# The first two output-projection tiles of four mixers computed together, in two halves

**Profile.** How to read it: one execution, slowest core, us unless ns; L and a number is a source line. 1 busy time by engine, 2 the same in 40 slices (tenths; PEclk the granted TensorE clock), 3 DMA queues, 4 the chain that set the end, 5 groups by cost and what they waited for, 6 DMA issues and landing times.

```text
span 1473.8 us, 25107 instructions
## 1 busy us (share of the span) xinstructions
PE 1359.4 (92%) x10580; PEld 1298.7 (88%) x10580; DVE 962.1 (65%) x1630; ACT 658.8 (45%) x1062; POOL 23.0 (2%) x48
## 2 busy tenths in 40 slices
PE   2899799999989999999999989999999898999996
PEld 1888699999978888999988879999998787899996
DVE  5567867886576677666566576666556655666654
ACT  1434345444444445444344554544444454544442
POOL 0000000000000000000000000000000000000000
PEclk9888699999999999999999999999999999999999
DMA  9836436767546553554534323454453332255451
GB/s 385 302 129 257 172 115 241 273 242 256 203 154 232 200 201 115 185 187 142 195 138 157 116 86 115 154 189 163 174 198 141 103 117 88 109 201 176 152 194 52
DMA packets 41197, 258.26 MB, mean 175 GB/s; under 512 B 4587, under 2 KB 6795, under 8 KB 16508
## 3 DMA queue, kind: packets, MB, share of 16 engines
q1 hardware_dynamic: 34320, 211.53, 40.1%
q0 software_dynamic: 5856, 42.21, 7.7%
q10 hardware_dynamic: 908, 2.91, 0.5%
HBM read 255.29 MB, written 1.08 MB: 174 GB/s over the span
## 4 chain that ended last, share of the span: by engine, by line
PE 73%; DVE 14%; ACT 7%; issue 4%; DMA 2%; DVEq 0%; ACTq 0%
PE bank L572 21%; PE bank L574 20%; PE bank L573 20%; PE bank L577 10%; DVE t L1534 6%; ACT t L1095 3%; DVE t L1564 3%; DVE t L1537 2%; DMA t<-wall 1%; DVE t L1815 1%; PE bank L814 1%; ACT t L1104 1%; DMA t<-crow 1%; ACT t L1236 1%; PE bank L784 1%
## 5 line engine op out<-in xcount | busy, mean ns | idle before, releaser
L572 PE MATMUL bank<-t 128*128 128x256 f32 (+2 forms) x2928 | 839.7, 287 | 21.3 <-DVE t L1534 12.0
L574 PE MATMUL bank<-t 128*128 128x256 f32 (+2 forms) x2928 | 831.9, 284 | 0.0
L573 PE MATMUL bank<-t 128*128 128x256 f32 (+2 forms) x2928 | 830.8, 284 | 0.0
L1534 DVE TENSOR_TENSOR t<-t 128x256 f32<-128x256 f32 (+7 forms) x583 | 579.4, 1007 | 225.5 <-ACT t L1095 173.9
L572 PEld LDWEIGHTS bank<-t 128*128 128x128 f32 x2928 | 558.6, 191 | 30.7 <-issue 23.5
L573 PEld LDWEIGHTS bank<-t 128*128 128x128 f32 x2928 | 559.6, 191 | 0.7
L574 PEld LDWEIGHTS bank<-t 128*128 128x128 f32 x2928 | 558.5, 191 | 0.3
L1095 ACT ACTIVATE t<-t 128x2048 fp32r<-128x2048 f32 (+3 forms) x213 | 364.5, 1713 | 50.5 <-PE bank L574 46.2
L577 PE MATMUL bank<-t 128*128 128x256 f32 (+11 forms) x1594 | 266.3, 336 | 64.5 <-DMA t<-consts 24.4
L577 PEld LDWEIGHTS bank<-t 128*128 128x128 f32 (+4 forms) x1594 | 211.7, 195 | 100.0 <-issue 25.5
L1104 ACT ACTIVATE t<-t 128x256 fp32r<-128x256 f32 (+1 forms) x138 | 60.1, 436 | 281.7 <-DVE t L1534 150.7
(11 more groups left out here) (81 smaller groups left out, 257.7 us busy)
## 6 DMA issues: line engine op xcount, KB each, us to landing
t<-wall SPq DMA_DIRECT2D x150, 1024.0 KB, 4.8
t<-wall SPq DMA_DIRECT2D x64, 704.0 KB, 4.1
t<-wall POOLq DMA_DIRECT2D x40, 1024.0 KB, 5.8
t<-wall SPq DMA_DIRECT2D x6, 512.0 KB, 3.7
t<-scratch SPq DMA_DIRECT2D x1, 2048.0 KB, 9.5
t<-wall SPq DMA_DIRECT2D x2, 576.0 KB, 3.7
t<-xin ACTq DMA_DIRECT2D x1, 1024.0 KB, 9.6
out<-t SPq DMA_DIRECT2D x1, 1024.0 KB, 3.9
```

Source lines behind the costliest of these rows:

```text
L572: e.matmul(out, lh, rh, start=first, stop=False, skip_group_check=True)
L573: e.matmul(out, lh, rl, start=False, stop=False, skip_group_check=True)
L574: return e.matmul(out, ll, rh, start=False, stop=last, skip_group_check=True)
L1534: return e.tensor_tensor(out, a, b, op)
```

**Old kernel.**

| | before |
|---|---|
| median of 3 runs | 1479.05 us |
| profiled execution, its own time | 1475.52 us |
| its span | 1473.8 us |
| TensorE matmul busy | 1359.4 us (92%) |
| VectorE busy | 962.1 us (65%) |
| ScalarE busy | 658.8 us (45%) |
| chain that ended last, TensorE's share | 73% |
| granted clock, 875 to 880 us / 880 to 885 / 885 to 890 (end of the first hybrid) | 0.98 / 0.50 / 0.84 |
| granted clock, 175 to 180 us / 180 to 185 (end of the first mixer) | 0.50 / 0.65 |

**Reference program.**

```python
# layer 0: mixer_ab (three attention branches and a windowed attention with sinks)
# layer 1: mixer_cd (attention and a stick-breaking attention)
# second block, layers 0 and 1:
    a_out = rmsnorm(dilated_attention(aq, ak, av).reshape(B, S, ATTN_WIDTH), attn_out_norm)
    g_out = o * jax.nn.silu(gr)                      # o: gated linear attention, normalized
    mixed = jnp.concatenate([a_out, g_out], axis=-1)
    return mixed @ w_out
...
        m = hybrid_mixer(rmsnorm(h, mix_pre_norm[l]), ...)
        h = h + rmsnorm(m, mix_post_norm[l])
        f = swiglu_2(rmsnorm(h, ffn_pre_norm[l]), w_gate[l], w_up[l], w_down[l])
        h = h + rmsnorm(f, ffn_post_norm[l])
```

**Change tried.** A generator `out_first` on TensorE takes output tiles 0 and 1 together, chunk by chunk: 12 multiplications for each chunk of the mixer's output. Its first four chunks are part of the fill in the first two mixers, and stand ahead of the last transposes in the hybrids; the last four follow those. `quicker` takes a generator's steps two at a time from a given turn on. In the first two mixers the transposes of chunks 0 to 3 move into the fill too, and the filler multiplications (`filled`) beside their last weave go. Banks are given by `OUT_BANK`. VectorE reads the four blocks of tiles 0 and 1 one after another when tile 1 has ended, then sums their squares, and only then goes on to the splits for tile 3 and for the first feed-forward tile; ScalarE's order is changed alike. Before, each tile's two reads and sums stood between one split and the next.

```diff
@@ -186,6 +186,7 @@
 STEP0 = [0, 24, 32, 40]
 DECAY_FILL = (0, 2, 4, 6, 8, 10, 11)
 STICK_OUT = (0, 2, 1, 3)
+OUT_BANK = ((2, 3, 0, 1), (2, 7, 0, 4), (2, 3, 0, 1), (2, 3, 0, 1))
 
 
 def numbers(tiles):
...
@@ -554,6 +555,14 @@
                     next(f, None)
                 going = next(main, 0) is None
 
+        def quicker(gen, after, by=2):
+
+            for n in itertools.count():
+                for _ in range(by if n >= after else 1):
+                    if next(gen, gen) is gen:
+                        return
+                yield
+
         def exp_ln_tables(e):
             e.add_instruction(mybir.InstLoadActFuncSet(
                 name=e.bass.get_next_instruction_name(), ins=[], outs=[], act_func_set_id=EXP_LN_SET))
...
@@ -685,19 +694,35 @@
                     rel[b] = [(s_take, TAKEN[m, "M", n0 + n, 1])]
                     yield
 
-            def out_proj(s, m, ks=range(KC)):
-                for t in range(4):
+            def out_first(s, m, ks):
+
+                two = []
+                for t in range(2):
                     k, h, l = split_tile("T")
-                    b = t % 4
+                    b = OUT_BANK[m][t]
                     claim(b)
                     q.wait_ge(s_lo, k + 1)
-                    two = (b, 5 if t == 3 else b)
-                    claim(two[1])
-                    parts = [(128, 1024 * c, banks[two[c]][:, 256 * c:256 * c + 256]) for c in range(2)]
-                    if t == 0:
-                        blocks2_first(parts, h, l, lambda kc: (s_ol, 8 * m + list(ks).index(kc) + 1), ks)
-                    else:
-                        blocks2(parts, h, l)
+                    rel[b] = [(s_y, 8 * s + 2 * t + 2)]
+                    two.append((b, h, l))
+                for n, kc in enumerate(ks):
+                    q.wait_ge(s_ol, 8 * m + n + 1)
+                    for b, h, l in two:
+                        for c in range(2):
+                            a = slice(1024 * c + kc * 128, 1024 * c + kc * 128 + 128)
+                            t = mm3(banks[b][:, 256 * c:256 * c + 256], h[:, a], l[:, a], HH[:, kc, :], HL[:, kc, :],
+                                    n == 0 and c == 0, n == KC - 1)
+                            if n == KC - 1:
+                                t.then_inc(s_grp, 1)
+                    yield
+
+            def out_proj(s, m):
+                for t in (2, 3):
+                    k, h, l = split_tile("T")
+                    two = (OUT_BANK[m][t], 5 if t == 3 else OUT_BANK[m][t])
+                    for b in two:
+                        claim(b)
+                    q.wait_ge(s_lo, k + 1)
+                    blocks2([(128, 1024 * c, banks[two[c]][:, 256 * c:256 * c + 256]) for c in range(2)], h, l)
                     for c in range(2):
                         rel[two[c]] = [(s_y, 8 * s + 2 * t + c + 1 if t == 3 else 8 * s + 2 * t + 2)]
                 stat_sum(2 * s + 1)
...
@@ -905,11 +930,16 @@
                     yield from compress()
                     yield from proj_T(0, AB_T[AB_Q:], AB_Q, (2, 3))
                     yield from compressed()
-
+                    yield from transposed(0, range(4), (2, 3))
+                    for _ in range(4):
+                        next(early)
+                        yield
+
+                early = out_first(s, 0, range(KC))
                 f = fill()
-                weave(attend(ab_steps(), 0), filled(f, 2))
+                weave(attend(ab_steps(), 0), quicker(f, 18))
                 drain(f)
-                drain(transposed(0))
+                drain(transposed(0, range(4, 8), (4, 5, 6, 7), 4), early)
                 out_proj(s, 0)
 
             def mixer_cd(s):
...
@@ -968,12 +998,16 @@
                     yield from proj_M(1, CD_M[1:2], 1, (2,))
                     yield from proj_T(1, CD_T[CD_Q + 2:], CD_Q + 2, (2,))
                     yield from proj_M(1, CD_M[2:], 2, (2,))
-
+                    yield from quicker(transposed(1, range(4), (7, 2)), 0, 2)
+                    for _ in range(4):
+                        next(early)
+                        yield
+
+                early = out_first(s, 1, (0, 1, 2, 3) + tuple(4 + c for c in STICK_OUT))
                 f = fill()
-                weave(stick(), filled(f, 2))
-                drain(f)
-                drain(transposed(1, range(4), (4, 5, 6, 2)))
-                out_proj(s, 1, (0, 1, 2, 3) + tuple(4 + c for c in STICK_OUT))
+                weave(stick(), f)
+                drain(f, early)
+                out_proj(s, 1)
 
             def hybrid(s, layer):
                 m = 2 + layer
...
@@ -1048,8 +1082,11 @@
                 f = fill2()
                 weave_before(attend(hy_steps(m), m), filled(f, 2))
                 drain(f)
-                drain(transposed(m, range(4), n0=4))
-                out_proj(s, m, (4, 5, 6, 7, 0, 1, 2, 3))
+                early = out_first(s, m, (4, 5, 6, 7, 0, 1, 2, 3))
+                for _ in range(4):
+                    next(early)
+                drain(transposed(m, range(4), (4, 5, 6, 1), 4), early)
+                out_proj(s, m)
 
             for c in range(KC):
                 stat_add(0, c)
...
@@ -1171,7 +1208,12 @@
                     yield
 
             def out_proj(s):
-                for t in range(4):
+                next_tile()
+                for m in range(4):
+                    q.wait_ge(s_y, 8 * s + m + 1)
+                    square(2 * s + 1, m, Y[:, m, :])
+                next_tile()
+                for t in (2, 3):
                     k = next_tile()
                     for m in (2 * t, 2 * t + 1):
                         if m < KC - 1:
...
@@ -1722,21 +1769,31 @@
                     background()
                     yield
 
-            def out_proj(s):
-                for t in range(3):
-                    k = next_tile()
-                    q.wait_ge(s_grp, GRP_END[k])
-                    for c in range(2):
-                        e.tensor_copy(Y[:, 2 * t + c, :], banks[t][:, 256 * c:256 * c + 256]).then_inc(s_y, 1)
-                    for c in range(2):
-                        add_square(s, 2 * t + c)
+            def out_proj(s, m):
+                def read(c, b):
+                    o = banks[b][:, 256 * (c % 2):256 * (c % 2) + 256]
+                    e.tensor_copy(Y[:, c, :], o).then_inc(s_y, 1)
+
+                next_tile()
+                q.wait_ge(s_grp, GRP_END[SPLIT[at.tile]])
+                for c in range(4):
+                    read(c, OUT_BANK[m][c // 2])
+                for c in range(4):
+                    add_square(s, c)
+                next_tile()
+                k = next_tile()
+                q.wait_ge(s_grp, GRP_END[k])
+                for c in (4, 5):
+                    read(c, OUT_BANK[m][2])
+                for c in (4, 5):
+                    add_square(s, c)
                 k = next_tile()
                 q.wait_ge(s_grp, GRP_END[k] - 1)
-                e.tensor_copy(Y[:, 6, :], banks[3][:, 0:256]).then_inc(s_y, 1)
+                read(6, OUT_BANK[m][3])
                 add_square(s, 6)
                 q.wait_ge(s_grp, GRP_END[k])
                 q.wait_ge(s_sq, 8 * (2 * s + 1) + 8)
-                e.tensor_copy(Y[:, 7, :], banks[5][:, 256:512]).then_inc(s_y, 1)
+                read(7, 5)
 
             def ffn(s):
                 f = s // 2
...
@@ -2041,15 +2101,17 @@
                     yield from proj_M(CD_M[1:2])
                     yield from proj_T(CD_T[CD_Q + 2:], CD_Q + 2, (2,))
                     yield from proj_M(CD_M[2:])
+                    yield from quicker(transposed(1, range(4), (7, 2)), 0, 2)
+                    for _ in range(4):
+                        yield
 
                 f = fill()
                 weave(stick(), with_side(f))
                 drain(f)
-                drain(transposed(1, range(4), (4, 5, 6, 2)))
                 for n, c in enumerate(STICK_OUT):
                     q.wait_ge(s_oh, 8 + 4 + n + 1)
                     tt(HL[:, 4 + c, :], stick_out(c), HH[:, 4 + c, :].bitcast(F), ALU.subtract).then_inc(s_ol, 1)
-                out_proj(s)
+                out_proj(s, 1)
 
             def hybrid(s, layer):
                 m = 2 + layer
```

More of the change, by code:

```diff
@@ L1309, in mixer_ab @@
                 f = fill()
-                weave(attend(ab_steps(), 0, after), f)
+                weave(attend(ab_steps(), 0, after), quicker(f, 18))
                 drain(f)
-                drain(transposed(0))
+                drain(transposed(0, range(4, 8), (4, 5, 6, 7), 4))
                 out_proj(0)
@@ L1486, in hybrid @@
                 drain(f, g)
-                drain(transposed(m, range(4), n0=4, scale_of=out_norm))
+                drain(transposed(m, range(4), (4, 5, 6, 1), 4, out_norm))
                 out_proj(s)
@@ L1996, in mixer_ab @@
                 at.hold = False
-                weave(attend(ab_steps(), 0, after), with_side(f))
+                weave(attend(ab_steps(), 0, after), with_side(quicker(f, 18)))
```

(4 more changed lines are left out.)

**Predicted.** In the hybrids it saw TensorE wait 4.24 us for the last normalization, with 96 multiplications still ahead. Gross gain 21.9 us, less 14.4 behind the tiles and about 1 for the clock: net 6.5 faster, 1472.5 us, range 1463 to 1481.

**Outcome.** Run time stayed within half a per cent, up by 0.29%.

| | before | after |
|---|---|---|
| median | 1479.05 us | 1482.76 us |
| range | 1473.62 to 1484.25 us | 1480.55 to 1487.41 us |
| ratio, 95% interval | | 1.0029, 1.0017 to 1.0041 |
| span of the profiled execution | 1473.8 us | 1479.1 us |
| TensorE matmul busy | 1359.4 us | 1360.3 us |

The kernel became slower by 0.29% (3.7 us between the medians). TensorE's busy time is the same, so the change moved waits. Three marks in each mixer place them: the exponential on ScalarE that ends the normalization before, VectorE's read of the second output tile (after the change the first joined read, since both tiles end together), and the logarithm on ScalarE that takes up the finished statistics. The table gives the distance between marks, in us, from the timelines of the two traces.

What follows compares the result with a forecast made beforehand.

Steps and rivals of the forecast that it cites:

- the tail: Behind the two joined tiles, statistics come about 15.9 us after them instead of 12.3: 3.6 us lost per mixer, 14.4 in all.
- a lower clock behind the longer wait: After the longer wait behind the joined tiles, about 1 us more goes to a lower clock.
- the gain in the hybrids: Hybrid mixers: 48 of 96 multiplications go ahead of the last transposes, so the two tiles end 4.9 us sooner in each.
- the gain of the first two mixers: Ahead of the joined tiles' end, early transposes and multiplications gain 6.5 us in the first mixer, 5.6 us in the second.
- The way to the other side: Crowded VectorE and TensorE delay the first two mixers' attention, no gain there; each tail costs 5 us: 1489 us; slower 0.14.

**Why the prediction was wrong.**

The forecast was 1472.5 us, 6.5 us faster, with a range from 1463 to 1481; the kernel took 1482.76, ratio 1.0029 (1.0017 to 1.0041). Its sum was 21.9 us gained ahead of the end of the joined tiles, 14.4 us lost behind it and 1 us lost to the clock.

**The main cause.** The change loses 14.0 us behind the joined tiles and 1.1 us to the clock in the stage that follows, and gains only 11.2 us ahead of them. Joining the first two output tiles makes them end at the same moment, and behind that moment stands a serial chain on two engines: read a tile, square it, split the next weights high on ScalarE (1.90 us), split them low on VectorE (2.29 us). Tile by tile this chain kept in step with TensorE: the reads came every 5.7 us, TensorE's time for a tile. Joined, it has two tiles' reads and sums and two splits in front of the third tile's read, and the statistics come 16.6 to 17.6 us behind the second tile in place of 13.5. With the three splits on that chain cut from 2048 to 256 columns in both kernels, the time behind the second tile is the same in both (12.6 us), and the changed one took 1462.47 us and the one before 1477.20: its loss of 3.7 us turned into a gain of 14.7 us (12.7 by ratios to the same kernel).

**Right: the tail,** what comes behind the joined tiles. From the durations of the splits the forecast had the statistics start 3.6 us later in each mixer, 14.4 us in all. The traces show 3.1 us each, 12.5 in all, and TensorE waits 1.10 us for the fourth tile where about 1.2 was forecast. For a lower clock behind the longer wait it had 1 us. It was 2.7: 1.55 us in the statistics of the two hybrids, which is in the 14.0, and the 1.1 us at the start of the feed-forward stages. Behind the first hybrid the granted clock was 0.77 and 0.89 in the two windows from 910 to 920 us, where it had been 1.00.

**Near: the gain in the hybrids.** In these two mixers the forecast put the multiplications by the first half of the chunks (the early half) into the 4.24 us in which TensorE had waited for the last normalization. It gave 4.9 us each; the traces of the kernel before and the changed one show 4.7 and 4.9, and the means over all variants 3.9 each, so the close match has some luck in it. The 4.24 us are filled, and the clock stays at 1.00 from 880 to 890 us, where it was 0.50 and 0.84. The rows of multiplications of 256 columns stand 0.21 us apart at the lower clock and 0.12 at the higher. The Trainium skill, "TensorE: Matmul & The Clock Gate", section "Wait — 56ns, not 53.3ns?", has matmuls start every N/1.2 ns on a cold array and N/2.4 + 2.5 ns on a warm one; for 256 columns this gives an estimate of 213 and 109 ns, which the rows meet at the lower clock and pass by about a tenth at the higher.

**Wrong: the gain of the first two mixers.** The step that failed is this term: 6.5 and 5.6 us forecast, 1.4 and 0.2 in the traces of the changed kernel and the one before, 10.5 us less in all; this alone turns 6.5 us faster into 4 us slower. A single pair of traces scatters here by some 3 us a mixer with nothing changed, so other readings of the two gains together count as well: 1.6 us by the means of three traces of each kind, and about 2.8 us by whole kernels, an estimate that the intervals leave open by some 2.5 us either way (with the change in the hybrids alone the kernel took 1477.89 us, so by ratios the change in the first two mixers costs 4.1 us, where what they lose behind their tiles and to the clock is 6.95). The highest is 7.8 us, in the pair with the cut splits. None reaches the 12.1 us of the forecast.

The sum treated the time in which TensorE waits as free for its early half. In the first mixer the fill (projections and other multiplications woven between the steps of attention) is now taken two steps a turn from the eighteenth turn, in the order of the program. TensorE so comes early to a multiplication of the fill whose input VectorE copies at 154.92 us, and stands idle for 2.95 us; it is busy 1.08 us of the 5 from 150 to 155 us, where it was 4.82. Then it works at a clock of 0.50 from 155 to 170 us (0.54, 1.00 and 0.66 before), and VectorE, busy 4.2 to 4.9 us in 5 there before, waits 1.79, 1.59 and 2.55 us for it. Before, the clock was 0.50 from 150 to 155 us as well, but TensorE had work there and came back to 1.00 by 160 us. The last transposes slip from 177.95 to 185.46 us, 7.5 us. From them to the end of the second output tile it is now 7.35 us in place of 15.95, 8.6 us less, since 48 multiplications and half of the transposes were moved ahead. The 1.4 us are what is left, with 0.3 us by which the two traces differ ahead of the mixer.

Two traces of variants with the same instructions there have the same wait, 3.10 us each, and scatter with the clock that follows: where it was 0.62, 1.00 and 0.56 from 155 to 170 us the first mixer took 152.90 us to the end of the second tile; where it was 0.50 all along, as in the changed kernel with its 155.54 us, it took 158.06. In the second mixer TensorE waits 1.93 us for VectorE at 519.45 us, and the 14 multiplications behind it take 4.45 us at a clock of 0.51, where 14 like them took 2.68 at full clock; and only the first of the four early chunks came before the last attention multiplication, the other three stood behind it, with the late half. How the slip divides between the quicker fill, the half clock and the filler multiplications (ones whose result nobody uses) that the change removed is not shown: no run takes one of them away alone.

**The way to the other side, as forecast, was half right.** It put a loss in the crowded attention, with no gain in the first two mixers and a tail of 5 us each, at 1489 us. The gain did nearly vanish there, the tail stayed at 3.1 to 4.1 us. But the crowded fill is no net cost: with the transposes and the early half of these two mixers put back behind the attention the kernel took 1487.76 us, 5.0 us more than the changed one. And with the change in the hybrids alone it took 1477.89 us, ratio 1.0001 (0.9988 to 1.0013), so the slowdown is that of the first two mixers, whose early gain doesn't pay for their tails.

**The new order of reads and splits** is not the cause either. With joined tiles and the old order the kernel took 1494.68 us, ratio 1.0097 (1.0080 to 1.0114): three full rounds of read, square and two splits then follow the joined end.

**What to carry to other kernels.**

A tile loop that looks bound by one engine can hide a serial chain on others that only just keeps pace; here a round of read, square and two splits took 5.25 us with no wait for TensorE (in the variant with joined tiles and the old order) against 5.7 us of multiplication. Joining two iterations of such a loop to start them earlier hands that chain a double load at the end, so price the chain from the joined end to the next use, as well as the time gained ahead. And work moved into another stage's waits is free only if the engine, which takes its program in order, still delivers in time to the engine that sets the pace there; here VectorE, which had set it, came to wait up to 2.55 us for TensorE. A single trace of each kernel can mislead by more than the effect: the same instructions took 152.9 to 158.1 us in three traces.

**What the runs showed of the hardware.**

A split of 2048 columns takes 1.90 us on ScalarE and 2.29 us on VectorE, with little spread (1.89 to 1.94 and 2.28 to 2.30 in four traces); one of 256 columns takes 0.40 us on ScalarE. The Trainium skill, "ScalarE: Activation LUTs", section "What ACT_TABLE_LOAD costs", gives an activation with immediate scale and bias 186 + 0.833 N ns; for 2048 columns this is an estimate of 1.89 us, and the rows agree with 1.90.

Unexpected was how easily the clock changes sides with a small shift of work: in the second mixer the half clock lay at 500 to 505 us before (0.57) and at 520 to 525 us after (0.51), and each kernel lost time in its own stretch. TensorE had waited 2.02 us for VectorE at 496.89 us before, and 1.93 us at 519.45 us after. A wait of 2.03 us at 499.82 us after was followed by a clock of 1.00, so the wait alone doesn't tell which side the clock takes.
